# A mixer's delta levels and the end of a two-block network: filler products placed behind a transposition, and gate, combination and output projection put into one block

## What was changed

Two edits are made.

**Delta levels.** `fill_level(h, more, 2 * n)` moves from ahead of the transpositions (L874) to behind them, so that both pieces of a level stand together.

**The end of the last layer.** `gate_project`, the combination block, the call of `out_project` and the storing block become one block. The two first gate slabs are split in the stages p = 23 and 24 of `dsw_heads`. `slab_products` takes a hook `after(half, m)`. The turnings of the log sums stand in the first gate half (after m = 1 and m = 3), the spreading of the weights of row block 4 * half + m stands behind each part m of the gate's second half, as two matmuls of rounded parts. Products go to other banks: the spread weights have one bank for each group instead of two. ACT takes the rounding of the combined rows (`high`) and of slabs 4 to 7 (`slab_high`), DVE keeps the subtractions (`low`, `slab_low`). The output is stored in eight transfers of 256 KB, each behind its addition.

```diff
--- before.py
+++ after.py
@@ -244,7 +244,7 @@
-    def slab_products(pe, ring, q, outs, w_of, a_of, done, value, nk=8, turn=0, per=0, before=None):
...
@@ -260,9 +260,11 @@
                     last = product3(outs[m][:], w_of(slab, m, k, kk), a_of(slab, m, k, kk), half == 0 and k == 0, half == 1 and k == nk // 2 - 1)
                 if half == 1:
                     last.then_inc(done, 1)
-            if half == 0:
-                last.then_inc(ring.used[j], 1)
-            else:
+                elif m == 3:
+                    last.then_inc(ring.used[j], 1)
+                if after is not None:
+                    after(half, m)
+            if half == 1:
                 pe.wait_ge(done, value)
                 pe.sem_inc(ring.used[j], 1)
@@ -868,10 +870,10 @@
                                         last = nc.tensor.matmul(o, Yc[:, u, :] if n else diag[:, 0:32], (Lb if n == 5 else La)[:, u, :], start=True, stop=True)
                                     inc(last, "level_w")
-                                fill_level(h, more, 2 * n)
                                 for g in range(3):
                                     ev["level_ws"].wait(pe, h, 3 * n + g + 1)
                                     inc(nc.tensor.transpose(bank[AB[g]][:, 0:P], Ws[:, g, :], ident), "level_t")
+                                fill_level(h, more, 2 * n)
                                 fill_level(h, more, 2 * n + 1)
                                 for g in range(3):
                                     if n:
...
@@ -2161,32 +2163,6 @@
...
+                            if N - 1 <= p <= N:
+                                ring.split(dve, p - N + 1)
                         store_out(N - 1)
-                        for q in range(2):
-                            ring.split(dve, q)
...
@@ -2591,102 +2567,201 @@
-                gate_project("dsw", (rounded(hh), rounded(h)), gs)
...
+                hsr = rounded(hs)
+                ltr = rounded(room)[0:NA, 0:2 * NG * SEQ].rearrange("p (a g n) -> p a g n", a=2, g=NG)
+                oc, ocl, och = O[:, 0], rounded(O)[:, 0], rounded(O)[:, 1]
+                GB = [[bank[b] for b in (1, 3, 5, 7)], [bank[b] for b in (4, 6, 0, 2)]]
+                TB = [[bank[b] for b in (0, 2, 4)], [bank[b] for b in (6, 0, 2)]]
+                CB = [bank[b] for b in (1, 3, 5)]
+                with nc.Block() as block:
+                    @block.sync
+                    def _(sp):
+                        sp.dma_start(hs[:], d["k_hs"]).then_inc(c_l, 16)
+                        for q in range(2, 8):
+                            ring.load_split(sp, q)
+                        for j in range(2):
+                            c = slice(512 * j, 512 * j + 512)
+                            for t in range(TX):
+                                sp.wait_ge(e_a, 4 * j + t + 1)
+                                sp.dma_start(out_rows[:, t, c], xt[:, t, c]).then_inc(e_st, 16)
+                        sp.wait_ge(e_st, 16 * 8)
+                    @block.tensor
+                    def _(pe):
+                        def turn_lse(x):
                             for g in range(NG):
+                                if x and g:
+                                    pe.wait_ge(c_a, g + 1)
+                                for b in range(TX):
+                                    last = nc.tensor.transpose(TB[x][g][0:NA, b * P:(b + 1) * P], lse[:, x, g, b, :], ident)
+                                last.then_inc(c_t, 1)
+                        def rep_weights(m):
                             for g in range(NG):
+                                if m:
+                                    pe.wait_ge(c_m, NG * (m - 1) + g + 1)
+                                elif g == 0:
+                                    pe.wait_ge(c_h, 1)
+                                    pe.wait_ge(c_d, 16)
+                                    pe.wait_ge(e_s, 4)
+                                for a in range(2):
+                                    last = nc.tensor.matmul(CB[g][:], hsr[:, m, :], ltr[:, a, g, :], start=(a == 0), stop=(a == 1))
+                                last.then_inc(c_r, 1)
+                        def lse_in_gate(half, m):
+                            if (half, m) == (0, 1):
+                                pe.wait_ge(c_d, 2)
+                                turn_lse(0)
+                            if (half, m) == (0, 3):
+                                turn_lse(1)
+                        def before_gate(m):
+                            pe.wait_ge(*((c_d, 10 + m) if m else (c_a, 4)))
+                        def weights_in_gate(half, m):
+                            rep_weights(4 * half + m)
+                        def before_out(m):
+                            if m == 0:
+                                pe.wait_ge(e_s, 8)
+                                pe.wait_ge(c_lo, 4)
+                        def rest_ready(half, m):
+                            if (half, m) == (0, 3):
+                                pe.wait_ge(c_lo, 8)
+                        slab_products(pe, ring, 0, GB[0], *fm((rounded(hh), rounded(h))), e_g, 4, after=lse_in_gate)
+                        slab_products(pe, ring, 2, GB[1], *fm((rounded(hh), rounded(h))), e_g, 8, before=before_gate, after=weights_in_gate)
+                        slab_products(pe, ring, 4, GB[1], *tm((och, ocl)), e_p, 4, before=before_out, after=rest_ready)
+                        slab_products(pe, ring, 6, GB[0], *tm((och, ocl)), e_p, 8, before=lambda m: pe.wait_ge(c_m, NG * KT) if m == 0 else None)
...
+                        def gate(m):
+                            act.wait_ge(e_g, m + 1)
+                            nc.scalar.activation(gs[:, m, :].rearrange("p (n s) -> p s n", s=4), GB[m // 4][m % 4][:].rearrange("p (s n) -> p s n", s=4),
...
+                        def slab_high(q):
+                            j, n = ring.where(q)
+                            nc.scalar.copy(ring.bufrs[j][:, 2048:4096], ring.bufs[j][:, 0:2048]).then_inc(ring.rounded[j], 1)
+                        def high(m):
+                            act.wait_ge(c_o, 3 * m + 3)
+                            nc.scalar.copy(och[:, m, :], oc[:, m, :]).then_inc(c_hi, 1)
...
+                        for m in range(4):
+                            gate(m)
+                        for m in range(3):
+                            high(m)
+                        gate(4)
+                        high(3)
+                        slab_high(4)
+                        gate(5)
+                        high(4)
+                        gate(6)
+                        gate(7)
+                        for m in range(5, KT):
+                            high(m)
+                        for q in range(5, 8):
+                            slab_high(q)
...
+                        ring.split(dve, 2)
...
+                        link(nc.vector.tensor_copy(ltr[:, 0], lt[:, 0:NG, :]))
+                        link(nc.vector.tensor_tensor(ltr[:, 1], lt[:, 0:NG, :], ltr[:, 0].bitcast(F32), ALU.subtract))
+                        ring.split(dve, 3)
+                        def slab_low(q):
+                            j, n = ring.where(q)
...
+                        for m in range(KT):
+                            if m >= 2:
+                                dve.wait_ge(c_o, 3 * (m - 1))
+                                low(m - 2)
                             for g in range(NG):
+                                dve.wait_ge(c_r, NG * m + g + 1)
+                                nc.vector.tensor_tensor(w[:, m % 2, g], O[:, g, m, :], CB[g][:], ALU.mult).then_inc(c_m, 1)
+                            if m == 6:
+                                slab_low(4)
+                        for m in range(KT - 2, KT):
+                            low(m)
+                        slab_low(5)
+                        slab_low(6)
+                        for j in range(2):
+                            if j == 1:
+                                slab_low(7)
+                            for t in range(TX):
+                                dve.wait_ge(e_p, 4 * j + t + 1)
+                                c = slice(512 * j, 512 * j + 512)
+                                nc.vector.tensor_tensor(xt[:, t, c], xt[:, t, c], GB[1 - j][t][:], ALU.add).then_inc(e_a, 1)
...
+                    def _(pool):
+                        for m in range(KT):
+                            pool.wait_ge(c_m, NG * (m + 1))
+                            v = w[:, m % 2]
+                            nc.gpsimd.tensor_tensor(v[:, 0], v[:, 0], v[:, 1], ALU.add).then_inc(c_o, 1)
+                            nc.gpsimd.tensor_tensor(v[:, 0], v[:, 0], v[:, 2], ALU.add).then_inc(c_o, 1)
+                            pool.wait_ge(e_s, m + 1)
         dsw()
...
-            @block.sync
-            def _(sp):
-                sp.dma_start(out[0].rearrange("(t p) n -> p t n", p=P), xt[:]).then_inc(s_out, 16)
-                sp.wait_ge(s_out, 16)
```

(48 more changed lines are left out.)

125 lines of the change are left out of this document (48 added, 77 removed).

## What the kernel has to compute

```
sol = triangular_solve(l_mat, rhs, lower=True, unit_diagonal=True)     # delta rule, per chunk and head

wts = softmax(stack(lses), axis=0)                    # last layer: weights of the three groups, per token and head
o = einsum('gbsh,gbshd->bshd', wts, stack(outs))      # combination
x = x + (o * silu(gate)) @ w_out                      # gate = h @ w_in[:, 9216:10240]
```

## Where the time went without the edit

| | |
|---|---|
| three runs | 2733.97, 2735.20, 2739.97 us; median 2735.2 |
| the profiled execution | 2740.91 us; span in the trace 2739.1 us |
| mean granted clock of TensorE | 0.939 of 2.4 GHz |
| PE busy | 2409.3 us, 88% of the span |
| DVE, ACT, POOL busy | 51%, 32%, 20% |
| delta heads (levels) | about 110 to 790 us of the span |
| last layer's end | 2554 to 2739.1 us of the span |

### Profiler output for the unedited kernel

How to read it: one execution, slowest core, us unless ns; L and a number is a source line. 1 busy time by engine, 2 the same in 40 slices (tenths; PEclk the granted TensorE clock), 3 DMA queues, 4 the chain that set the end, 5 groups by cost and what they waited for, 6 DMA issues and landing times. The chain is left out here.

```text
span 2739.1 us, 37957 instructions
## 1 busy us (share of the span) xinstructions
PE 2409.3 (88%) x14784; PEld 1859.8 (68%) x14784; DVE 1384.3 (51%) x2363; ACT 883.8 (32%) x1983; POOL 534.6 (20%) x392
## 2 busy tenths in 40 slices
PE   6999999999879998499999489996689999999777
PEld 3555565556555776388888378884579899999535
DVE  3455665565553334589972234344254555554363
ACT  3332323233331000133321235553035555555110
POOL 1333443344240000033330000000001011111031
PEclk9999999999989999799999689998889999999768
DMA  7110111011102322133332212220312222222101
GB/s 251 47 55 23 54 54 54 23 51 49 35 20 71 108 77 77 48 99 99 93 95 90 63 31 62 62 62 1 83 47 70 70 59 82 70 70 78 40 23 62
DMA packets 221543, 178.34 MB, mean 65 GB/s; under 512 B 11877, under 2 KB 196948, under 8 KB 218224
## 3 DMA queue, kind: packets, MB, share of 16 engines
q1 hardware_dynamic: 220912, 176.32, 21.4%
q10 hardware_dynamic: 511, 0.37, 0.0%
HBM read 174.57 MB, written 2.10 MB: 64 GB/s over the span
## 5 line engine op out<-in xcount | busy, mean ns | idle before, releaser
L244 PE MATMUL bank<-dsw_slabs_r,dsw_h_high_r 128*128 128x384 f32 x1536 | 401.7, 342 | 15.0 <-DVE dsw_slabs_r L2440 11.8
L784 PE MATMUL bank<-h_fm,slab_ring 128*128 128x512 f32 (+1 forms) x768 | 314.2, 532 | 9.0 <-DVE inverse_t L1276 6.5
L244 PEld LDWEIGHTS bank<-dsw_slabs_r,dsw_h_high_r 128*128 128x128 f32 x1536 | 272.5, 189 | 24.3 <-DVE dsw_slabs_r L2440 12.1
L244 PE MATMUL bank<-dsw_slabs_r,dsw_h_fm_r 128*128 128x384 f32 x768 | 258.3, 336 | 0.0
L1695 DVE SCALAR_TENSOR_TENSOR ffn_gated_fm<-ffn_grid,ffn_conv_columns,ffn_gated_fm 128x512 f32<-128x512 f32 x176 | 194.7, 1106 | 14.5 <-ACT ffn_gated_fm L1665 9.0
L784 PEld LDWEIGHTS bank<-h_fm,slab_ring 128*128 128x128 f32 x768 | 131.2, 190 | 102.6 <-issue 90.3
L220 DVE CAST slab_ring_r<-slab_ring 128x2048 fp32r<-128x2048 f32 (+1 forms) x36 | 41.9, 1165 | 240.7 <-DMA slab_ring<-in_w_in 66.7
L244 PE MATMUL bank<-ffn_h_high_r,slab_ring_r 128*128 128x512 f32 x480 | 150.4, 392 | 8.6 <-PEq L534 8.6
L2440 DVE TENSOR_TENSOR dsw_slabs_r<-dsw_slabs,dsw_slabs_r 128x1536 fp32r<-128x1536 f32 x48 | 84.3, 1758 | 131.2 <-ACT dsw_slabs_r L2346 131.1
L244 PEld LDWEIGHTS bank<-dsw_slabs_r,dsw_h_fm_r 128*128 128x128 f32 x768 | 144.6, 188 | 0.0
L244 PE MATMUL bank<-fox_slabs_r,fox_h_high_r 128*128 128x384 f32 x512 | 134.5, 344 | 6.9 <-DVE fox_slabs_r L1999 6.9
(11 more groups left out here) (457 smaller groups left out, 5238.0 us busy)
## 6 DMA issues: line engine op xcount, KB each, us to landing
dsw_slabs<-in_dsw_w_in SPq DMA_DIRECT2D x144, 256.0 KB, 4.5
slab_ring<-in_w_in SPq DMA_DIRECT2D x52, 512.0 KB, 3.9
slab_ring<-in_w_ada SPq DMA_DIRECT2D x16, 1024.0 KB, 5.0
fox_slabs<-in_fox_w_in SPq DMA_DIRECT2D x64, 256.0 KB, 4.9
slab_ring<-in_w_up SPq DMA_DIRECT2D x30, 512.0 KB, 4.7
ada_slabs<-in_w_ada SPq DMA_DIRECT2D x4, 2048.0 KB, 14.0
ffn_third_slab<-in_w_up SPq DMA_DIRECT2D x14, 512.0 KB, 5.2
slab_ring<-in_w_down SPq DMA_DIRECT2D x14, 512.0 KB, 4.4
```

The lines of the kernel that those rows point to most:

```text
L244: last = nc.tensor.matmul(o, w[i], a[j], start=start and n == 0, stop=stop and n == 2)
L784: last = nc.tensor.matmul(bank[bk][:, o:o + cols.stop - cols.start], w[:, j, k, :], hT[:, k, cols], start=(k == 0), stop=(k == KT - 1))
```

## On the chip

Run time went down by 2.8%.

The changed kernel takes 2661.8 us (median of 4 runs, 2658.5 to 2665.1) and the kernel before 2735.4 (2734.0 to 2740.0), a ratio of 0.9718 with a 95% interval of 0.9701 to 0.9734. The forecast was 2665.8 with a range of 2653 to 2685. In a second comparison, with 5 runs of it and 9 of the kernel before, the ratio was 0.9704 (0.9691 to 0.9717). The profiled execution took 2660.0 with a span of 2658.2; the profile of before had 2739.1, so the two traces are 80.9 us apart. The medians are 73.6 apart, the ratio stands for 77.1.

A forecast was written before the change was run, and what follows sets the result against it. It took the serial end of the last layer and, in the delta levels, a chain round the engines as bounds. Gains 8.8 + 6.8 + 53.8 = 69.4 us from the median 2735.2 gave 2665.8 us, range 2653 to 2685.

The forecast's parts named there:

- The forecast case: Whole kernel: all three terms hold, 69.4 us gained, 2665.8 us; chance 0.58.
- term 1: Delta levels: pieces behind the transposition save 0.21 us a level over 42 levels, 8.8 us, bounds 0 to 13.
- term 3: Joined end of the last layer: it takes 122.3 us instead of 176.1, gain 53.8 us, bounds 49 to 59.
- Term 2: First two gate slab splits: they fit into DVE's waits in the attention, so the first gate matmul comes 6.8 us earlier.
- the stretch of DVE to 5.4: Slab 4's subtraction beside POOL: alternative reading where it slows in proportion to 5.4 us and the end comes 2 us later.
- A: Delta levels: they give nothing because another wait catches each; 2674.6 us, chance 0.14.
- B: Joined end: the combination runs looser, in the old pace with ACT late; term 3 is 49, 2670.6 us, chance 0.10.
- C: Joined end: the combination runs tighter than counted; term 3 is 59, 2660.6 us, chance 0.10.
- D: Gate's second half: PE's clock stays at 1.2 GHz through the eight steps; term 3 is 29, 2690.4 us, chance 0.06.
- E: Delta levels: PE's clock falls to 1.2 GHz, a level takes 9.0 us; 2833 us, slower than before, chance 0.02.

The follow-up runs named there:

- y3: Changed kernel with ACT doing slab 5's rounding ahead of row block 7's, DVE's subtractions exchanged likewise, the sixth rounding before the last gate activation: end 120.75 us against 122.8.
- both level kernels: Kernel before with only the projection piece moved behind the transposition, in all levels (ratio 0.9941) or in three of six (ratio 0.9974).
- y1: Changed kernel with DVE's split of slab 2 moved behind the inverse of the weight sums: end 119.05 us against 122.8.
- y2: Changed kernel with slab 2's split behind the inverse and slab 3's split behind the first three multiplications: end 119.04 us against 122.8.

## Looking back

### Why the prediction was right, point by point

- **The sum.** 69.4 us forecast, 77.1 by the ratio, 77.7 by the parts. The time was inside the range, 4 us under the forecast. The forecast case held but for the size of term 1 and for two errors in term 3 that cancelled.
- **Term 1, levels: the mis-sized term.** 0.21 a level forecast, 0.42 measured, 17.6 us instead of 8.8, and above the upper bound of 13. The mechanism was right: the piece ahead of the transposition held it up, and behind it PE's order sets the level. The step that failed is "so L887 starts at 3.37 ... the last starts at 3.93 ... with the 1.09". Measured: L889 starts at 3.23 and the next level 1.58 behind it, where I had 0.56 + 1.09 = 1.65. The two pieces take 1.82 together and not twice 0.96, since the 0.96 was taken from a piece with a transposition behind it; and the 1.09 was taken from an L887 group that had waited for DVE: from its start to L892 it is 0.35 us, where each of three groups without a wait takes 0.28. A few hundredths in each step were half of a gain that was itself the small difference of two long sums. The bound was built from the same rows and shared their error. Had I summed PE's own five groups in the rows that I had, 0.93 + 0.52 + 1.92 + 0.84 + 0.74 (the last from L892 to L869, a row of that level), it would have been 4.95, and the 0.96, taken twice although only one transposition is left, would have said that even this is too long.
- **Term 2, splits:** 6.8 forecast, 6.84 in the traces and 6.85 when put back. Both fitted.
- **Term 3, the end:** 53.8 forecast, 53.3 by the traces, 53.4 by the kernel that has it alone. Slab 2, weights, the pace and slab 5 came within 0.2 us of the forecast, the wait of PE at 5.34 for 5.8, the tail at 3.16 for 3.0. Two things in it were wrong and the size came right by luck. The pace of 4.5 was put down to POOL and DVE, with PE at 4.1; it is PE's: 12 products take 2.95 and the 6 spread matmuls 1.59, 4.54 together, 0.25 and 0.27 each and not 0.23. POOL and DVE alone are faster: where they catch up, in the kernel with spare matmuls, DVE's multiplications are 4.32 apart. And the loss of clock behind the idle was said to be covered by DVE; it was not. The first step took 7.7 us, from 35.8 to 43.5, and spare matmuls gave 3.0 of it back. With the clock at 1.00 slab 5 was there at 82.47, so the forecast of 85.6 was 3.1 too long: it let every step follow DVE's late first multiplication, but DVE caught up (in the kernel with spare matmuls it did the first six multiplications in one go, 3.75 us). The clock's loss, priced at nothing, was as large. By the forecast's own sign ("I am wrong if the second gate half or the levels show a clock under 1") this part of it failed.
- **The long subtraction beside POOL.** The prediction let DVE wait for POOL. It was the other way: DVE took 2.28 us, unhindered, and POOL's addition beside it took 3.27 instead of 1.29, 2 us late. Neither is the stretch of DVE to 5.4. The Trainium skill (SBUF — State Buffer, Who interferes with whom) calls the port pair an exclusive lock; the trace agrees: the subtraction started 0.16 us ahead of POOL's addition and POOL's 3.27 is its own 1.29 and 1.98 of the 2.28 that DVE held. The time came out right, since the next subtraction waited 1.42 us for ACT instead, whose rounding stood behind a gate activation. That order is what y3 took away.
- **The rivals.** A is out by both level kernels, B and C by the end of 122.8. D: the clock did fall, but for one step and not for eight; E: the levels run at 1.00 with no idle. The Trainium skill (TensorE: Matmul & The Clock Gate, A second HAM failure mode: psum-queue depth-cycling) was the source beside D; these traces can't decide it here, since PE has no pause between the steps at all (26.00 us busy of 26.00). The single pauses of 0.30 us between two pairs of slabs (as at 2562.82 and 2632.30) brought no fall by themselves.

### What to carry to other kernels

Where a stage's length is one engine's own work once a wait is gone, sum that engine's bare group times and take this as the bound; a difference of two chains with gaps in both is too coarse for a term that is paid 42 times. Behind each new wait of PE look for the next weights or slabs that an idle engine could have made earlier, and price the clock behind the wait with the wait itself: here 3 us behind 1.6. And let the last store be small.

### What the runs showed of the hardware

- The clock falls behind short idles, but not behind all of them. It fell behind 1.59, 5.34 and (once) 2.09 us. It stayed behind 1.97 us in the changed kernel and 1.96 in y1 and y2, at the same instruction as the 2.09, and behind 0.75. So 1.59 us was followed by a fall in one place and 1.97 by none in another: the length alone does not decide. What does is open.
- The same program's executions differ by where the clock falls and comes back, in stages that the change doesn't touch. The kernel with the splits put back ran 20 us of the fox layer at the lower level:

```profile
1860.00:1880.00 20.00, 15.53 (x81) 11.49 (x82) 2.85 (x12) 6.76 (x18) 0.00 (x0) 0.50 0.00 0
```

and the changed kernel, with the same work in that layer, at the higher:

```profile
1860.00:1872.00 12.00, 6.88 (x67) 5.09 (x64) 2.40 (x12) 4.97 (x15) 0.00 (x0) 1.00 0.00 0
```

The two timelines move 6.7 us apart at that place and stay 5.4 apart behind it, nearly as much as the second term. A term of this size is settled by the trace of its own stage, not by a few medians.
